# Time mixing of a hybrid decoder: another order of VectorE's work within a step

### What does this kernel compute?

```python
def wkv7_scan(r, decay, k, v, kk, a, s0):
    def step(S, inp):
        r_t, w_t, k_t, v_t, kk_t, a_t = inp
        sa = jnp.einsum('bhij,bhj->bhi', S, -kk_t)
        S = (S * w_t[:, :, None, :] + sa[..., None] * (kk_t * a_t)[:, :, None, :]
             + v_t[..., None] * k_t[:, :, None, :])
        return S, jnp.einsum('bhij,bhj->bhi', S, r_t)
...
    y, s_new = wkv7_scan(r, decay, k, v, kk, a, s0.astype(jnp.float32))
    mean = jnp.mean(y, -1, keepdims=True)
    var = jnp.mean(jnp.square(y - mean), -1, keepdims=True)
    y = (y - mean) * lax.rsqrt(var + GN_EPS)
    y = y * gn_g.reshape(A_HEADS, A_HEAD_DIM) + gn_b.reshape(A_HEADS, A_HEAD_DIM)
    y = y + jnp.sum(r * k * r_k, -1, keepdims=True) * v
```

### What does the change do?

It reorders VectorE's list for a step. Level 1 goes ahead of the first masks, the centring of y (norm_a) goes behind level 2, and z (prep_z) and the variance of y (norm_b) go behind level 4. No operation is added, removed or resized.

```diff
             for t in range(STEPS):
-                run([(masks, t, 0), (level, t, 1), (masks, t, 1), (norm_a, t - 2), (prep_cprev, t + 1), (level, t, 2),
-                     (prep_kn, t + 1), (state, t - 1, 0), (prep_kp, t + 1), (level, t, 3), (prep_b, t + 1), (norm_b, t - 2),
-                     (prep_w, t + 2), (prep_a, t + 2), (prep_z, t + 1), (level, t, 4), (prep_kk, t + 2), (state, t - 1, 1),
+                run([(level, t, 1), (masks, t, 0), (masks, t, 1), (prep_cprev, t + 1), (level, t, 2), (norm_a, t - 2),
+                     (prep_kn, t + 1), (state, t - 1, 0), (prep_kp, t + 1), (level, t, 3), (prep_b, t + 1),
+                     (prep_w, t + 2), (prep_a, t + 2), (level, t, 4), (prep_z, t + 1), (norm_b, t - 2), (prep_kk, t + 2), (state, t - 1, 1),
                      (level, t, 5), (norm_c, t - 2), (turned, t + 1), (prep_bonus, t + 1),
                      (mask_zb, t + 1, 0), (mask_zb, t + 1, 1), (blocks_of_two, t + 1, 0), (blocks_of_two, t + 1, 1),
                      (prep_ss, t + 2)])
```

### What did one profiled run look like?

One profiled execution on the slowest core, in us unless ns is written; L12 is line 12 of the kernel. 1 busy time (PEld: TensorE's weight loads), 2 busy tenths in 40 slices (PEclk: granted clock), 3 DMA queues, 4 the chain that ended last, 5 costly groups with the idle time before them and its releaser, 6 DMA issues. The chain is left out here.

```text
span 2011.9 us, 44100 instructions; the slowest of 8 cores (1993.1 to 2011.9 us)
## 1 busy us (share of the span) xinstructions
PE 1707.6 (85%) x19219; PEld 1483.5 (74%) x19219; DVE 865.8 (43%) x1781; ACT 390.4 (19%) x959; POOL 731.6 (36%) x430
## 2 busy tenths in 40 slices
PE   6699999999999977888887888389979999968345
PEld 6699999999999965776766777368857777746221
DVE  3210122222233327887887878586570000035133
ACT  2200000000021113433433443221120000025110
POOL 3022201221132125555555545478534566300111
PEclk9899999999999988999999999689979999979677
DMA  6622244443331263133265320157223333255412
GB/s 163 142 73 84 60 139 141 147 135 131 117 103 55 55 138 67 36 69 75 51 152 145 67 48 13 44 161 252 66 85 111 126 125 128 98 146 163 165 49 80
DMA packets 126960, 211.51 MB, mean 105 GB/s; under 512 B 16485, under 2 KB 78024, under 8 KB 126402
## 3 DMA queue, kind: packets, MB, share of 16 engines
q1 hardware_dynamic: 110018, 147.37, 24.4%
q0 software_dynamic: 16064, 50.41, 10.1%
q10 hardware_dynamic: 688, 10.93, 1.9%
HBM read 145.41 MB, written 75.81 MB: 110 GB/s over the span
## 5 line engine op out<-in xcount | busy, mean ns | idle before, releaser
L212 PE MATMUL ei_ps<-ei_w_high,x_high 128*128 128x340 f32 (+6 forms) x1144 | 360.0, 315 | 38.8 <-DVE x_low L263 23.1
L212 PE MATMUL ei_ps<-ei_w_low,x_high 128*128 128x340 f32 (+6 forms) x1144 | 359.4, 314 | 0.0
L212 PE MATMUL ei_ps<-ei_w_high,x_low 128*128 128x340 f32 (+6 forms) x1144 | 359.3, 314 | 0.0
L212 PEld LDWEIGHTS ei_ps<-ei_w_high,x_high 128*128 128x128 f32 (+1 forms) x1144 | 213.4, 187 | 41.2 <-DVE x_low L263 35.9
L190 POOL TENSOR_TENSOR ei_w_high<-ei_w,ei_one 128x2720 fp32r<-128x2720 f32 (+4 forms) x12 | 53.9, 4491 | 497.1 <-PE ei_ps L212 487.8
L212 PEld LDWEIGHTS ei_ps<-ei_w_low,x_high 128*128 128x128 f32 (+1 forms) x1144 | 213.3, 186 | 1.1
L212 PEld LDWEIGHTS ei_ps<-ei_w_high,x_low 128*128 128x128 f32 (+1 forms) x1144 | 213.2, 186 | 1.1
L423 PE MATMUL oi_ps<-oi_w_high,x_high 128*128 128x512 f32 (+1 forms) x352 | 144.0, 409 | 12.7 <-POOL oi_w_low L394 6.3
L423 PE MATMUL oi_ps<-oi_w_low,x_high 128*128 128x512 f32 (+1 forms) x352 | 141.7, 402 | 0.0
L423 PE MATMUL oi_ps<-oi_w_high,x_low 128*128 128x512 f32 (+1 forms) x352 | 141.6, 402 | 0.0
L286 DVE TENSOR_TENSOR ei_stage<-ei_ps,ei_mu 128x336 f32<-128x336 f32 (+5 forms) x85 | 42.8, 504 | 223.0 <-PE ei_ps L212 220.2
(11 more groups left out here) (296 smaller groups left out, 3581.4 us busy)
## 6 DMA issues: line engine op xcount, KB each, us to landing
oi_w<-in_odd_w_in POOLq DMA_DIRECT2D x8, 2048.0 KB, 8.9
em_rkv<-s_p SPq DMA_DIRECT2D x32, 384.0 KB, 5.5
em_rkv<-s_p_before POOLq DMA_DIRECT2D x32, 384.0 KB, 6.3
s_p<-oi_stage SPq DMA_DIRECT2D x42, 256.0 KB
s_p<-ei_stage SPq DMA_DIRECT2D x60, 168.0 KB
s_p_before<-ei_stage SPq DMA_DIRECT2D x60, 168.0 KB
ei_x_in<-in_xT SPq DMA_DIRECT2D x15, 512.0 KB, 7.1
out_kv_sample<-in_cache ACTq DMA_DIRECT2D x15, 512.0 KB, 4.4
```

The costliest lines, as they stand in the source:

```text
L212: mm = nc.tensor.matmul(ps[n % NB][0:rows, 0:cw], x[:, k, :], w[:, k, :], start=(k == 0 and i == 0), stop=(k == KD - 1 and i == 2))
```

### How long did it take before?

| | |
|---|---|
| median of 3 runs | 2015.63 us (2010.14 to 2062.26) |
| profiled execution | 2013.94 us, span of its slowest core 2011.9 us |
| busy share over the span | PE 85%, DVE 43%, ACT 19%, POOL 36% |
| time mixing | 17 tiles, from about 772 to 1293 us of the span |
| a step of it, from one first mask (1002.63) to the next (1033.36) | 30.73 us |
| DVE busy in 1002.6 to 1033.6 | 24.98 us |
| DVE, mean of one: mask of the products (4 a step) | 548 ns |
| DVE, mean of one: product of levels 1 to 4 (2 a level) | 395 ns |
| DVE, y's centring: sum, scale, subtract | 678, 254, 742 ns |
| DVE, y's variance: sum, scale | 675, 464 ns |
| DVE, z | 757 ns |

### What did the forecast say?

It took the chain VectorE shares with TensorE as the bound, VectorE from the first state on: 0.8 to 0.9 us over some 16 steps, 14 us, raised to 20 us for the clock; 1996 us, range 1978 to 2009 us.

### Faster or slower?

New time over old: 0.9916, so faster.

The changed kernel takes 1997.85 us (median; 1993.88 the lowest) where the kernel before takes 2015.63 us. The ratio is 0.9916, with a 95% interval of 0.9898 to 0.9933. It is faster by 0.8%. Some executions of every kernel here ran slower on one die, at a lower granted clock (the highest of after is 2071.5 us); ratios leave them out, medians do not.

The account below looks back on a forecast made before the run.

Parts of the forecast that it names:

- the split of the sum: Of 20 us in all, 14 us from the new order; the rest from TensorE's clock staying up in part of the steps.
- The list was worth 0.8 to 0.9 us a step: VectorE's waits before the states: first state 0.1 us sooner, 0.74 us before the second gone; 14 us over the steps.
- The first state 0.1 us sooner, and about 1.3 us if the clock stays up: Chunk 0's state comes 0.1 us sooner; if the clock stays up, the cumulative product ends about 1.3 us sooner.
- the way to the other side: Low clock moves on to cprev's chain, level 2 and the first state; each step 0.5 us longer, 2024 us.
- A third for the clock: Chance of a third that the shorter wait after level 1 keeps TensorE's clock up, 2.0 us a step.
- a new wait of 1.1 us: On TensorE, in front of the cumulative product: waiting for the masks opens a new hole of 1.1 us.
- 16 full steps, all of them at 30.7 us: Time mixing: every step repeats every 30.7 us, and the gain per step counts over some 16 full steps.
- the clock's case: Shorter hole after level 1 keeps TensorE's clock up: 2.0 us a step, 32 us in all; chance a third.
- The centring fills VectorE's wait before the first state: Centring (1.7 us) no longer fills VectorE's wait before cprev but the one before chunk 0's state, 1.37 us.

### Why the prediction came out right, and which of its steps did not

The prediction was 1996 us; measured were 1997.85 us. The direction and the place were right, but the split of the sum was not: the larger part was to come from the new order alone, and TensorE's clock was to give a part in some steps. By the steps both gave about the same. That the number came so close is in part luck, since two errors nearly cancelled.

**The main cause.** The change shortens TensorE's wait for VectorE ahead of level 1's second product from 1.35 to 0.42 us and takes away its wait of 1.75 us ahead of level 4's. Both keep TensorE's clock up, the first far more often: the low clock began by the first wait in 53 of 103 steps and behind the second in 12, and in the changed kernel by neither in any of 85, with 4 low stretches left elsewhere. The second also takes VectorE's idle time before the second state out of a stretch in which VectorE is the limit. A step at full clock takes 29.5 us with the old list and 28.6 us with the new one. Against the mean of 30.38 us before, the clock is worth 30.38 - 29.5 = 0.9 us a step and the list 29.5 - 28.6 = 0.9 us. From these 28.6 us to the measured mean of 28.86 us, 0.26 us are given back. Over 12 steps that is 10.6 + 10.8 - 3.1 = 18.3 us; 1.4 us more are given back in the step that also loads the next stage's inputs, and the median fell by 17.8 us. This split holds for the steps. As whole kernels, those in which only the clock was kept up gained 4 to 6 us (ratios 0.9979 and 0.9972), with the step means at 29.62 and 29.63 us.

**The list was worth 0.8 to 0.9 us a step: right, for steps at full clock.** The reason given was that level 4 ahead of z and the variance ends TensorE's 1.75 us wait, and that VectorE then no longer idles 0.74 us before the second state. With this move alone the two states stand 9.52 us apart instead of 10.46, and steps with the full clock take 28.6 instead of 29.5 us. The whole 0.9 us comes from there.

**The first state 0.1 us sooner, and about 1.3 us if the clock stays up: the first half failed, the second held roughly.** The first state comes 1.05 us sooner after the start of the reordered part than in the low-clock step of before. All of this is the clock: among steps at full clock it comes 13.6 us after the first mask with either list. And with the new order but the low clock (TensorE's wait made 1.68 us again) it came half a microsecond later than before, 15.26 against 14.76 us. So the way to the other side that the prediction names, the low clock falling on cprev, level 2 and the first state, is real. It did not come because the clock stayed up, and even then the shorter stretch between the states outweighs it (steps of 30.3 against 30.7 us).

**A third for the clock: the step that failed.** That the shorter wait keeps the clock up was given one chance in three, because a new wait of 1.1 us was foreseen in front of the cumulative product. That wait is there, 1.13 us, and the clock stays up all the same. Three runs show that the wait after level 1 decides. With two idle products in it and the old list, the low clock began there in none of 101 steps, and the mean step fell from 30.38 to 29.62 us, ratio 0.9979 (0.9958 to 0.9999). With only level 1 moved ahead of the masks, which makes the wait 0.42 us, it began there in none of 103, and the mean step was 29.63 us. With the new list and the wait made 1.68 us again, it began there in 65 of 95 steps, a step with the low clock took 30.3 instead of 28.7 us, and the kernel took 2010.1 us. The Trainium skill, in "TensorE: Matmul & The Clock Gate", section "A second HAM failure mode: psum-queue depth-cycling", tells of a kernel in which TensorE idles briefly between groups of matmuls, often enough that the clock swings between half and full rate. The trace agrees: in the step shown of the kernel before, TensorE waits 0.41 us (until 1006.28) and 1.35 us (until 1009.09), with the clock at 0.50 behind the second.

**16 full steps, all of them at 30.7 us: too many of both.** The 2.0 us a step of the clock's case was priced at 32 us. There are 12 such steps on a core, since the first three take 23 to 27 us and one is set by loads, and over a third of the steps before (38 of 103) already kept the clock. This overprice and the underpriced chance of the clock nearly cancelled.

**The centring fills VectorE's wait before the first state: right, with no worth shown.** With the rest of the new order and only the centring left in its old place, the kernel took 2003.65 us, ratio 0.9927 (0.9901 to 0.9953) against 0.9916 (0.9898 to 0.9933), and its shortest usual step is the same 28.6 us. The idle time moves: 1.28 us before cprev or 1.53 us before the state. More of its steps take 29.4 us (34 of 96 against 13), but the ratios do not tell the two kernels apart.

**What was given back and not foreseen.** TensorE shows pauses in which it waits for nothing that the profile names. In the stretch from 840 to 1020 us, those of 0.3 us and more add up to 7.3 us over eight cores before, 18.1 us after, and 25.4 us with the centring in its old place. With the idle products and the old list they add up to 30.0 us, and yet 81 of that kernel's 96 steps take their 29.5 us: while VectorE still has its own idle time before the states, a pause costs nothing that can be seen. In the changed kernel 14 of the 15 full-clock steps of 29.3 to 29.5 us hold such a pause, and 7 of the 58 of 28.6 to 28.8 us. By estimate, 13 steps that are 0.8 us longer make 0.11 us of the 0.26 us when spread over 96, and the 4 steps with a low clock, 2 to 4 us longer, about as much again. One of the pauses:

```profile
857.17 0.28 PE L1229 MATMUL em_b<-em_S,em_zr 64*64 64x64 f32 x3 [1.18 <-issue]
```

The step it lies in takes 29.5 us, and this pause was followed here by VectorE waiting 1.01 us for level 4's first product. What causes the pauses was not tried and stays open. So does the 1.4 us in the step with the loads, which is within the spread of the cores.

### What carries over to other kernels?

When one engine's list is reordered, price each wait of TensorE twice: for what it delays, and for the clock behind it. Here a wait of 1.35 us cost some 1.2 us more in the steps in which the clock fell, and filling it with useless products made the kernel 0.2% faster. Count the steps at either clock over all cores before pricing one of them by the number of steps; the step that is looked at need not be the mean. Do not expect time from moving a part from one idle place of its engine to another in the same chain: here none was shown.

### What did the runs show that was not expected?

- The same wait brings the clock down in some steps and not in others: by the 1.35 us after level 1 it falls in 53 of 103 steps and, with level 4 moved, in 25 of 87. In the kernel before, runs of steps at 30.7 us and at 29.5 us follow each other on one core.
- The idle time after level 1 and before the cumulative product adds up to much the same before (1.35 us in one piece) and after (0.42 and 1.13 us, with 1.15 us of products between), and only the first is followed by the low clock, in 53 of 103 steps against none of 85.
- A longer wait is not the worse one: in the kernel before, the wait at level 4 was 1.6 us or more in 63 steps and was followed by a low clock in 12; the wait after level 1, at most 1.35 us, was in 53.
- In every low stretch of the mixing the clock is granted at 0.50; a value between this and 1.00 appears only for a microsecond that holds the change itself.
- TensorE's transposition of z waits for VectorE's second state in the changed kernel, which it did not before:

```profile
890.74 0.63 PE L1139 MATMUL em_b<-ident,em_zn 128*128 128x128 f32 x4 [0.77 <-DVE em_S L915]
```

It lies behind the state on VectorE and costs nothing in this step: from the second state to the next step's first mask it is 5.49 us (895.21 - 889.72), and 5.51 us before. But the 4 low stretches that the changed kernel has left all begin within 2.1 us behind this same wait, in steps in which it was 1.0 to 1.4 us, and those steps take 30.8 to 32.3 us. One of them, on core 2:

```profile
1165.07 0.75 PE L1139 MATMUL em_b<-ident,em_zn 128*128 128x128 f32 x4 [1.21 <-DVE em_S L915]
```

So the reordering did not only close waits; it opened one that can bring the clock down where it grows.
